# Spreading the late conditioning pieces one per tick, behind each gate unit's chain, and moving one activation load between them

**Profile.** How to read it: one execution, slowest core, us unless ns; L and a number is a source line. 1 busy time by engine, 2 the same in 40 slices (tenths; PEclk the granted TensorE clock), 3 DMA queues, 4 the chain that set the end, 5 groups by cost and what they waited for, 6 DMA issues and landing times. The chain is left out here.

```text
span 742.9 us, 10973 instructions; the slowest of 8 cores (734.7 to 742.9 us)
## 1 busy us (share of the span) xinstructions
PE 704.8 (95%) x4004; PEld 522.3 (70%) x4004; DVE 504.1 (68%) x823; ACT 422.2 (57%) x808; POOL 343.4 (46%) x266
## 2 busy tenths in 40 slices
PE   4988799999999999999999999999999999989996
PEld 2545466776777777767777677669899998658964
DVE  3645895876959779779779733835677776582564
ACT  2425787565773454355435555537698788575523
POOL 0002265293491102002011283275978889979860
PEclk9999999999999999999999999999999999999999
DMA  8997637164160672552632243036544443686501
GB/s 236 305 299 224 191 82 224 45 178 135 58 225 2 215 211 84 171 170 93 217 116 86 86 124 104 1 114 204 172 130 135 140 137 114 174 257 189 161 1 56
DMA packets 37477, 108.96 MB, mean 147 GB/s; under 512 B 3504, under 2 KB 12976, under 8 KB 37424
## 3 DMA queue, kind: packets, MB, share of 16 engines
q1 hardware_dynamic: 37424, 108.26, 47.0%
HBM read 107.20 MB, written 1.05 MB: 146 GB/s over the span
## 5 line engine op out<-in xcount | busy, mean ns | idle before, releaser
L1620 PE MATMUL bank<-w_hi,h_hi 128*128 128x512 f32 x560 | 232.4, 415 | 3.9 <-ACT w_hi L733 2.8
L1621 PE MATMUL bank<-w_hi,h_lo 128*128 128x512 f32 x560 | 218.9, 391 | 0.0
L632 POOL TENSOR_TENSOR lf_lo<-e_t,lf_hi 128x512 bf16<-128x512 f32 x36 | 52.8, 1467 | 257.8 <-DVE lf_hi L1347 251.0
L621 POOL TENSOR_TENSOR w_lo<-raw,w_hi 128x512 bf16<-128x512 f32 x86 | 117.0, 1361 | 93.7 <-ACT w_hi L733 87.5
L1630 PE MATMUL bank<-w_lo,h_bf 128*128 128x512 bf16 x560 | 132.9, 379 | 2.6 <-DVE w_lo L1111 2.6
L1620 PEld LDWEIGHTS bank<-w_hi,h_hi 128*128 128x128 f32 x560 | 105.4, 188 | 32.7 <-ACT w_hi L733 3.7
L733 ACT ACTIVATE w_hi<-raw 128x1024 fp32r<-128x1024 f32 x92 | 94.8, 1051 | 48.3 <-DMA raw<-w_pan 46.2
L1621 PEld LDWEIGHTS bank<-w_hi,h_lo 128*128 128x128 f32 x560 | 105.3, 188 | 22.5 <-issue 0.7
L623 POOL TENSOR_TENSOR w_lo<-raw,w_hi 128x512 bf16<-128x512 f32 x86 | 120.7, 1403 | 0.0
L1630 PEld LDWEIGHTS bank<-w_lo,h_bf 128*128 128x128 bf16 x560 | 52.9, 98 | 60.1 <-issue 6.0
L1640 PE MATMUL bank<-h_hi,w_hi 128*128 128x256 f32 x320 | 82.4, 296 | 1.0 <-DVE zs L1430 0.9
(11 more groups left out here) (233 smaller groups left out, 1201.8 us busy)
## 6 DMA issues: line engine op xcount, KB each, us to landing
raw<-w_pan SPq DMA_DIRECT2D x92, 512.0 KB, 4.0
raw<-ada_late SPq DMA_DIRECT2D x36, 512.0 KB, 4.6
acc<-w_pan SPq DMA_DIRECT2D x20, 512.0 KB, 6.7
xt<-x_turn SPq DMA_DIRECT2D x18, 512.0 KB, 5.5
ada_ring<-ada SPq DMA_DIRECT2D x16, 512.0 KB, 10.6
xnat<-x_nat SPq DMA_DIRECT2D x16, 512.0 KB, 5.0
x<-x_nat SPq DMA_DIRECT2D x2, 512.0 KB, 5.8
wg<-w_grp SPq DMA_DIRECT2D x1, 1024.0 KB, 9.0
```

Of the source, the lines that this page charges most:

```text
L621: pool.tensor_tensor(w_lo[:, b, 2 * q, :], raw(i)[:, 0:HALF], w_hi[:, b, 2 * q, :].bitcast(FP32), ALU.subtract)
L632: pool.tensor_tensor(lf_lo[:, u % 2, :], e_t[:, u % 2, :], lf_hi[:, u % 2, :].bitcast(FP32), ALU.subtract).then_inc(s["f_lo"], 1)
L1620: pe.matmul(dst, hi[:, k, c], w_hi[:, b, k, :], start=(k == 0), stop=False)
L1621: pe.matmul(dst, lo[:, k, c], w_hi[:, b, k, :], start=False, stop=False)
```

**Starting point.**

| what | value |
|---|---|
| time, median of 3 runs | 744.76 us (743.14 to 746.49) |
| profiled execution, its own time | 744.72 us |
| its span on the slowest core | 742.9 us (cores 734.7 to 742.9) |
| TensorE matmul busy | 704.8 us, 95% |
| VectorE busy | 504.1 us, 68% |
| ScalarE busy | 422.2 us, 57% |
| GpSimd busy | 343.4 us, 46% |
| granted TensorE clock, mean by core | 0.993 to 0.998 |

**Reference program.**

```python
shift, scale, gate = _adaln(c, ada_w[i], ada_b[i])      # silu(c) @ ada_w + ada_b
hx = rmsnorm(x, norm_w[i]) * (1.0 + scale) + shift
f_f, f_b, i = jnp.split((h @ w_in[:, :3 * HGRN_WIDTH]), 3, axis=-1)
f = lb[d] + (1.0 - lb[d]) * jax.nn.sigmoid(f_pre)       # gate; k = 1 - f, log f summed over tokens
b_c = jnp.cumsum(_chunk(log_f), axis=3)
k_end = k_c * jnp.exp(b_last[:, :, :, None, :] - b_c)
u = jnp.einsum('bhnck,bhncv->bhnkv', k_end, v_c)
```

**Change tried.** The late pieces are listed differently: before, one each at ticks 28, 29 and 57, and in slots 4 to 6 two at each of positions 0 to 2, three at position 3 and one each at positions 4 and 5. Now there is one at every tick from 28 to 57, and a second one at positions 1 and 3 of slots 4 to 6. In an F tick the piece stood between the clamp and the multiply by the bound; now it stands at the end of the unit's chain, behind the rounding to `lf_hi`. In a V tick of position 2 it now stands behind the chunk's normalisation. The load of the next slot's first chunk in natural order is issued before the last two late pieces of a slot.

```diff
-LATE_TICKS = sorted([28, 29, 35, 43, 51, 57] + [8 * _s + _p for _s in range(4, NOTHER) for _p in (0, 0, 1, 1, 2, 2, 3, 3, 4, 5)])
+LATE_TICKS = sorted(list(range(28, 58)) + [8 * _s + _p for _s in range(4, NOTHER) for _p in (1, 3)])
...
+            ahead = set()
             for slot in range(1, CTXF):
...
-                load_chunk(2 * slot + 2)
+                if slot not in ahead:
+                    load_natural(2 * slot + 2)
+                load_turned(2 * slot + 2)
...
                 for l in late[2 if slot > NVAR else 0:]:
                     load_piece(PIECE_OF["late", l // LATE, l % LATE])
+                    if l == late[-3] and slot + 1 < CTXF:
+                        load_natural(2 * slot + 4)
+                        ahead.add(slot + 1)
...
                 pieces = late_pieces(t) if kind != "F" else []
-                ahead = len(pieces) if t % 8 < 2 else 1 if t % 8 == 2 else 0
+                ahead = 1 if t % 8 < 2 else 0
                 for late in pieces[:ahead]:
                     late_piece(late)
...
                     for n in chunk_split(t):
                         split_chunk(n, ("hi",))
-                    for late in late_pieces(t):
-                        late_piece(late)
                     dve.wait_ge(s["f_l1"], u + 1)
...
                     dve.tensor_copy(lf_hi[:, u % 2, :], e).then_inc(s["f_hi"], 1)
                     if splits:
                         dve.tensor_tensor(g, g, l, ALU.add).then_inc(s["f_g"], 1)
+                    for late in late_pieces(t):
+                        late_piece(late)
```

More of the change, by code:

```diff
@@ L499, in load_turned @@
                 sp.dma_start(xt[:, n % 2, :, :], x_turn[n, :, :, :]).then_inc(s[f"xt_in{n % 2}"], 16)
-            def load_chunk(n):
-                load_natural(n)
-                load_turned(n)
             def load_piece(i):
```

**Predicted.** The prediction took TensorE to bound the kernel: -1.3 us for `diag` waits gone plus 2.0 us of added stall gave +0.7 us on 744.76, so 745.4 us, range 742.4 to 748.2.

**Effect.** Run time went up by 2.3%.

The changed kernel took 763.37 us (median of 4 runs, 760.57 to 769.20) against 745.62 us of the kernel before on the same chip (4 runs, 743.14 to 747.89): a ratio of 1.0232, 95% interval 1.0186 to 1.0279. It is slower by about 17 us; 745.4 us had been predicted, with 748.2 as the upper bound. Some executions of every kernel run slower with a lower clock on one die: the ratios and intervals here leave them out, while the times in us are medians of all executions.

The account below looks back on a forecast made before the run.

Parts of the forecast that it names:

- TensorE bounds the kernel here, and at most about 2 us can be gained: In the 190 us holding the late pieces, TensorE waits 1.3 us for `diag` and 0.7 us for `lf_lo`.
- Behind the chain a piece hides nothing: In F ticks, the moved piece no longer fills VectorE's wait for ScalarE's exp and log.
- A piece costs 1.29 us there: In an F tick, a piece of 1.29 us on VectorE, formerly filling a wait, becomes exposed behind the chain.
- In slots 4 and 5 I expect no stall, since the sums of the late units come after a whole tick: In slots 4 and 5, no TensorE stall: late units' sums come after a whole tick, and V ticks follow.
- only ticks 54 to 56: Ticks 54, 55 and 56, which had no late piece, each get one.
- About 2 us more of waiting in the eight gate ticks in a row: Ticks 52 to 59: VectorE about 2.1 us later by unit 55, so TensorE's stall grows by about 2 us.
- The `diag` waits go: Thinner V ticks and position 2's normalisation ahead of its piece remove TensorE's 1.3 us wait for `diag`.

**Why the prediction was wrong.**

The main cause of the slowdown is where the late pieces of the gate ticks stand on VectorE: behind the unit's chain instead of between its clamp and its multiply. There they delay the subtraction that makes `k_til`, for which TensorE then waits 7.3 to 9.6 us by core between 200 and 470 us, and not at all before. With that placement undone alone, and the new list and the moved load kept, the kernel took 0.9972 of the time before (0.9930 to 1.0014), against 1.0232 with it. The forecast was +0.7 us; about +17 us were measured.

- *TensorE bounds the kernel here, and at most about 2 us can be gained.* Borne out. In the 270 us that hold all late pieces TensorE was not busy for 0.3 to 2.8 us by core before and for 0.1 to 3.2 us with the placement undone, and no gain beyond the spread was seen.
- *Behind the chain a piece hides nothing.* Right: putting back only the pieces of the gate ticks without a split (all but positions 6 and 7 of slots 3 to 6, in which VectorE also splits a chunk into high and low parts) cut one wait for `k_til` from 2.06 to 0.62 us, 1.44 us for the two ticks ahead of it, and the loss from 2.3% to 0.65%.
- *A piece costs 1.29 us there.* Too small. Alone it took 1.28 us, but directly behind `lf_hi` it runs beside GpSimd's subtraction and took 2.32 us in the split ticks, or made GpSimd take 2.27 us. Three instructions earlier it took 1.28 us, the interval between two `k_til` subtractions fell from 9.45 to 8.41 us, and the waits for `k_til` from 7.3 to 2.2 us. Other waits grew there, and the time itself was too uncertain to tell the gain (1.0122, 1.0004 to 1.0240).
- *In slots 4 and 5 I expect no stall, since the sums of the late units come after a whole tick.* This is the step that failed. It looked at the decay sums of the second token tile. The wait came at the first tile's second unit, for another product: VectorE's delay also moves the subtraction that makes `k_til`, and its slack in slot 3 of the kernel before was 1.50 us (exponential done at 242.07, used at 243.57). VectorE came to that subtraction 3.67 us later, counted from the clamp of tick 28. TensorE waited 2.06, 0.80 and 2.20 us for it at the first tick behind the gate halves of slots 3, 4 and 5, on core 2. The forecast also named only ticks 54 to 56 as gate ticks that newly get a piece; ticks 30, 31, 38, 39, 46 and 47 get one too, and with the old list, which leaves them free, the waits for `k_til` were gone on every core.
- *About 2 us more of waiting in the eight gate ticks in a row.* Near in size by luck: 0.64 + 0.55 + 1.61 = 2.8 us on core 2, against none there before, but mostly for `k_til`, not for `lf_lo`, which the forecast had worked it out for.
- *The `diag` waits go.* The small ones went; a new one of 0.7 to 3.4 us came. The last natural chunk queues behind a weight piece that needs the `raw` buffer of the last late piece, and that piece now comes later in tick 57. Issuing the chunk first removed this wait on all cores, with 1.4% of loss left (1.0140, 1.0080 to 1.0199).
- *Nothing was said of the clock.* Each wait was priced at its own length. Behind some waits TensorE ran for a few us at half its clock: on four of eight cores behind the wait of 2.06 us, on five behind that of 2.20, on all six that waited over 2.3 us for `diag`. By an estimate from the granted clock this cost 1.7 to 6.8 us by core, mean 4.5, where the kernel before lost none.

Together: 9.9 us more in which TensorE was not busy and 4.5 us of low clock, mean over cores, between 200 and 470 us. The rest of the 17 us, about 3, is within the ratio's interval (14 to 21 us) and wasn't traced further.

The new list of ticks and the placement don't add: the list costs nothing that can be measured with the old placement, and the placement costs 1.0% (1.0055 to 1.0140) with the old list, but 2.3% with the new one, which puts a piece into every split tick too. The load moved ahead of the late pieces made no difference by itself (1.0015, 0.9973 to 1.0057).

**What to carry to other kernels.**

Filler work on an engine that takes turns with another belongs into the stretch in which it would wait anyway; at the end of the chain it delays everything that follows in program order. So before moving it, list every result that this engine hands on within the next tick or two, with the slack of each to its use, and not only the result that was last to arrive so far. Where TensorE has nearly no idle time, a stall can cost more than its length: here the slow clock behind the stalls added about 4.5 us to 9.9, though not behind every one.

**What the runs showed of the hardware.**

- A 128x1024 multiply-add of VectorE with two SBUF operands took 1.28 us alone and 2.32 us when GpSimd's subtraction had started 0.44 us ahead of it; with VectorE first, GpSimd's took 2.27 us instead of 1.30. In both orders the second ended 1.1 to 1.2 us after the first: they took turns, and did not both slow down.
- The granted clock of TensorE fell from 2.4 to 1.2 GHz behind waits of 2.06 and 2.20 us and during one of 3.36 us on core 2, and not behind 0.80 us. Eight state matmuls took 2.02 us instead of 1.05 behind the first of them. The same wait did not do this on every core (four of eight for 2.06 us, five for 2.20), and waits of 1.61 us did it on two cores and one of 1.21 us on core 6. Where the clock fell, it cost about 1.7 us, and 3.4 behind the waits over 3 us, so cores with nearly the same waits lost between 1.7 and 6.8 us: a single core's trace says little about this term.
